# A decoder block with product-key experts: the second pass of two queues as straight code instead of loops

## The chip, the cores and the metric

The kernel runs on one core of a Trainium2 chip. The core has five engines, each with its own instruction queue: TensorE (PE), VectorE (DVE), ScalarE (ACT), GpSimd (POOL) and SyncE (SP), which only issues transfers here. They meet through semaphores. The metric is the device time of one execution in microseconds, as the median of several runs.

## The reference

One decoder block over 512 tokens of 1024 features in float32. A mixer (gated convolution and attention) comes first; then a channel mixer that picks, for each token and each of eight heads, 16 of 16384 experts:

```python
v1, i1 = lax.top_k(s1, PEER_TOPK)
v2, i2 = lax.top_k(s2, PEER_TOPK)
...
top_s, pos = lax.top_k(cand_s, PEER_TOPK)
eidx = jnp.take_along_axis(cand_i, pos, axis=-1)
g = jax.nn.softmax(top_s, axis=-1)
...
u = eu[it]
a = jax.nn.gelu(jnp.einsum('ckd,cd->ck', u, ht).astype(jnp.float32), approximate=False) * gt
return jnp.einsum('ck,ckd->cd', a.astype(ht.dtype), ev[it])
```

So each token needs 128 rows of `expert_u` and 128 rows of `expert_v`. Both tables are 64 MB.

## The kernel before

The tables are streamed in 128 chunks of 128 experts (512 KB each) and every expert is computed for every token of a half; a gate that is zero for all but the chosen experts does the selection. The tokens are two halves of 256. A first pass over `expert_u` computes the GELU of all experts for the second half and spills it to device memory; beside it the gates of the first half are built and spilled.

The second pass, the stretch of this change, takes one chunk of U and one chunk of V per step. For the first half of the tokens, TensorE multiplies U chunk e + 2 (`u_tile`, lines L1397 to L1399, 24 matmuls: float32 split into a high and a low part, three products for each of eight feature tiles) and V chunk e (`v_tile`: eight full float32 matmuls at L1664 and twelve split ones at L1671 to L1673). For the second half, GpSimd gathers the chosen rows of `expert_v` and their spilled GELUs by indirect transfers (L610, L616), and VectorE adds them up (L1343).

What a step e holds on each queue:

- TensorE, a loop of two chunks (63 iterations): V product e, then U product e + 2. The U product's result has one buffer, so the next U product waits for the GELU of the one before.
- ScalarE (`v_step`, L873): the GELU of U product e (L880, waits for `chunk_used`, and for `prod_ready` of chunk e - 3); the high part of raw U chunk e + 2 (`again_split`, L855); the high part of the gated product (`prod_hi`, L866); the high part and the copy of V chunk e + 1 (`value_take`, L861 and L862). Chunks 0 to 3 are written out, chunks 4 to 123 are a hardware loop of four chunks with 30 iterations (L897), chunks 124 to 127 are written out.
- SyncE (`v_step`, L520): the load of U chunk e + 6 into a ring of four (`load_again`, L409), as soon as VectorE has used the slot; the load of V chunk e + 4 into another ring of four (`values_load`, L416), when ScalarE and VectorE have used it; after every fourth chunk the load of the gates of the group after next (`gate_load`, L508). Chunks 0 to 7 are written out, chunks 8 to 119 are a hardware loop of eight chunks with 14 iterations (L535), chunks 120 to 127 are written out.
- VectorE and GpSimd are written out chunk by chunk: gated product (L1312), low parts (L1319, L1352, L1357), row sums; gathers.

Of the kernel before, what the change touches and what calls it, by code (L numbers as in the profile page):

```python
# [39 lines left out]
NK = 128  # L40
# [5 lines left out]
RING = 4  # L46
# [17 lines left out]
GROUP = 4  # L64
# [26 lines left out]
def build(nc, x_t, small, w_fg, sub_keys, w_ada, w_front, out_t):  # L91
# [4 lines left out]
    with ExitStack() as ctx:  # L96
# [299 lines left out]
        def _(sp):  # L396
# [6 lines left out]
            def load_again(e, s):  # L403

                if isinstance(e, int) and e < POOL_LO + RING:
                    sp.wait_ge(lo_ready, C_E + e - RING + 1)
                else:
                    sp.wait_ge(u_lo_ready, e - (POOL_LO + RING - 1))
                sp.dma_start(raw[:, s % RING, :], w_front[C_U + e]).then_inc(raw_loaded[s % RING], 16)  # L409

            def values_load(e, s):

                if not isinstance(e, int) or e >= RING:
                    sp.wait_ge(values_ready, e - (RING - 1))
                    sp.wait_ge(value_lo_ready, e - (RING - 1))
                sp.dma_start(values_in[:, s % RING, :], w_front[C_E + e]).then_inc(values_loaded[s % RING], 16)  # L416
# [90 lines left out]
            def gate_load(g, buf):  # L507
                sp.dma_start(gates[:, buf, :, :], gate_dram[g]).then_inc(gate_in[buf], 16)  # L508
# [11 lines left out]
            def v_step(e, s, chunk=True, values=True, group=None):  # L520

                if chunk:
                    load_again(e + 6, s + 6)
                if values:
                    values_load(e + 4, s + 4)
                if group is not None:
                    sp.wait_ge(prod_ready, e + 1)
                    gate_load(group, s // GROUP % 2)

            def group_after(g8, s):  # L530
                return g8 * 2 + (s // GROUP + 2) if s % GROUP == GROUP - 1 else None

            for e in range(8):
                v_step(e, e, group=group_after(0, e))
            with sp.Fori(1, NK // 8 - 1) as i:  # L535
                for s in range(8):
                    v_step(i * 8 + s, s, group=group_after(i, s))
            for e in range(NK - 8, NK):
                v_step(e, e % 8, chunk=e + 6 < NK, values=e + 4 < NK)

            for n, j in enumerate((4, 5, 6, 7, 0, 1, 2, 3)):
                sp.wait_ge(out_ready, 2 * (n + 1))
# [96 lines left out]
        def _(act):  # L639
# [178 lines left out]
            def weights_exp(pair):  # L818
                act.wait_ge(topk_done, pair + 1)
                some = slice(pair * HALF, (pair + 1) * HALF)  # L820
                a.activation(picked[:, 2, some], picked[:, 2, some], ACT.Exp).then_inc(gate_exp, 1)
# [27 lines left out]
            def again_split(e, q, s):  # L849
                act.wait_ge(raw_loaded[s], 16 * (q + (C_E // RING + 1)))  # L850
                if isinstance(e, int) and e < PAIRED:
                    act.wait_ge(chunk_used, C_E + e - RING + 1)
                else:
                    act.wait_ge(chunk_used, e + (C_E - PAIRED + 1))
                a.activation(whi[:, s % PAIRED, :], raw[:, s, :], ACT.Copy).then_inc(hi_ready, 1)  # L855

            def value_take(e, q, s):
                act.wait_ge(values_loaded[s], 16 * (q + 1))
                if not isinstance(e, int) or e >= PAIRED:
                    act.wait_ge(values_used, e - (PAIRED - 1))  # L860
                a.activation(value_hi[:, s % PAIRED, :], values_in[:, s, 0:SPLIT], ACT.Copy).then_inc(value_hi_ready, 1)  # L861
                a.activation(value[:, s % PAIRED, :], values_in[:, s, SPLIT:D], ACT.Copy).then_inc(values_ready, 1)  # L862

            def prod_hi(e, s):
                act.wait_ge(prod_ready, e + 1)
                a.activation(phi[:, s % PAIRED, :], prod[:, s % PAIRED, :], ACT.Copy).then_inc(phi_ready, 1)  # L866
# [6 lines left out]
            def v_step(e, q, s, chunk=True, take=True):  # L873

                act.wait_ge(chunk_used, e + (C_E + 1))
                if not isinstance(e, int) or e >= RING:
                    act.wait_ge(prod_ready, e - (RING - 1))
                else:
                    act.wait_ge(gelu_stored[s], 16 * (NK // RING + 1))
                a.activation(gout[:, s, :], u_again, ACT.Gelu).then_inc(gelu_done, 1)  # L880
                if chunk:
                    again_split(e + PAIRED, q + (s + PAIRED) // RING, (s + PAIRED) % RING)
                prod_hi(e, s)
                if take:
                    value_take(e + 1, q + (s + 1) // RING, (s + 1) % RING)
# [7 lines left out]
            for e in range(RING):  # L893
                v_step(e, 0, e)
                if e == 1:
                    weights_exp(1)
            with act.Fori(1, NK // RING - 1) as i:  # L897
                for s in range(RING):
                    v_step(i * RING + s, i, s)
            for e in range(NK - RING, NK):  # L900
                v_step(e, e // RING, e % RING, chunk=e + PAIRED < NK, take=e + 1 < NK)

# [844 lines left out]
```

## Time and profile before

| | |
|---|---|
| median of 3 runs | 1723.54 us (1721.83 to 1727.91) |
| profiled execution | 1720.47 us, span 1718.5 us |
| mean granted TensorE clock | 0.961 |
| PE / DVE / POOL / ACT busy | 94% / 77% / 58% / 43% of the span |
| device memory read and written | 443 MB, 258 GB/s over the span |

The span runs from the first to the last instruction of the program. "Busy" counts an engine's own work; instructions of the sequencers (registers, branches, semaphores, issuing of transfers) are not counted in it. The end of a matmul is modelled. The second pass is the last 900 us of the span.

### The profile page before, as it was taken

The page shows a single profiled execution, that of the slowest core. Times are in us where ns is not written, and L with a number is a line of the kernel's source. Part 1 is how long each engine was busy: PE and PEld are TensorE (multiplying, and loading weights), DVE is VectorE, ACT ScalarE, POOL GpSimd, SP SyncE. Part 2 cuts the span into 40 slices and gives each one's busy share as a digit, 9 for nine tenths or more (in the row PEclk, how much of TensorE's full clock was granted, in tenths as well). Part 3 has the DMA queues.
Part 4 walks back from the last instruction along what each step waited for, and adds up shares of the span by engine and source line. Part 5 has one row for each costly group of instructions (what it writes and reads, how often), then busy time and mean ns, then how long its engine had stood idle before and what let it go on. Part 6 is the DMA issues. An engine that isn't in the chain of part 4 may idle for free.

```text
span 1718.5 us, 31268 instructions
## 1 busy us (share of the span) xinstructions
PE 1608.6 (94%) x10682; PEld 1474.7 (86%) x10682; DVE 1316.9 (77%) x2271; ACT 744.1 (43%) x1248; POOL 998.5 (58%) x720
## 2 busy tenths in 40 slices
PE   5999999999999999999898998999899989988997
PEld 3786777789999999999788888998888979988897
DVE  7586657778969888799377776887677868777788
ACT  3443432335765555544434333443343434333442
POOL 4432223335887767787565566765656666656661
PEclk9899999899999999999899998999899989998999
DMA  7335446124878888898688888998888989988894
GB/s 294 114 101 168 142 134 228 62 86 122 230 225 256 257 277 278 260 296 257 232 320 298 319 321 302 350 353 313 304 321 321 341 305 348 356 294 308 328 354 160
DMA packets 175112, 444.06 MB, mean 258 GB/s; under 512 B 23112, under 2 KB 72392, under 8 KB 174928
## 3 DMA queue, kind: packets, MB, share of 16 engines
q1 hardware_dynamic: 130000, 309.04, 52.9%
q0 software_dynamic: 45056, 134.38, 21.3%
q8 instruction: 22, 0.36, 0.1%
q14 instruction: 34, 0.28, 0.1%
HBM read 407.68 MB, written 35.67 MB: 258 GB/s over the span
## 4 chain that ended last, share of the span: by engine, by line
PE 85%; DVE 5%; issue 4%; another core or an unknown queue 3%; DMA 2%; ACT 1%; DVEq 1%; SPq 0%; ACTq 0%
PE ps L1399 18%; PE ps L1397 18%; PE ps L1398 18%; PE ps L1664 12%; PE ps L1673 3%; PE ps L1672 3%; PE ps L1671 3%; DVE adasum L960 2%; PE ps L1629 2%; DMA ada<-w_ada 2%; PE ps L1517 1%; PE ps L1535 1%; PE ps L1596 1%; PE ps L1526 0%
## 5 line engine op out<-in xcount | busy, mean ns | idle before, releaser
L1397 PE MATMUL ps<-ahi,whi 128*128 128x256 f32 (+1 forms) x2320 | 699.2, 301 | 33.5 <-ACT gout L880 22.4
L1398 PE MATMUL ps<-alo,whi 128*128 128x256 f32 (+1 forms) x2320 | 694.9, 300 | 6.7 <-issue 6.6
L1399 PE MATMUL ps<-ahi,wlo 128*128 128x256 f32 (+1 forms) x2320 | 694.6, 299 | 6.7 <-issue 6.6
L575 POOL TENSOR_TENSOR wlo<-raw,whi 128x1024 fp32r<-128x1024 f32 x178 | 439.2, 2478 | 351.7 <-ACT whi L647 351.3
L1397 PEld LDWEIGHTS ps<-ahi,whi 128*128 128x128 f32 x2320 | 453.2, 195 | 49.1 <-ACT gout L880 24.3
L1398 PEld LDWEIGHTS ps<-alo,whi 128*128 128x128 f32 x2320 | 453.3, 195 | 19.4 <-issue 9.5
L1399 PEld LDWEIGHTS ps<-ahi,wlo 128*128 128x128 f32 x2320 | 452.7, 195 | 18.1 <-issue 7.0
L610 POOL DMA_INDIRECT rows<-w_stream,row_at x256 | 289.1, 1129 | 258.4 <-DVE ps L1343 178.6
L616 POOL DMA_INDIRECT coef<-gelu_spill,coef_at x256 | 256.2, 1001 | 78.0 <-issue 78.0
L1343 DVE SCALAR_TENSOR_TENSOR ps<-rows,coef,ps 128x1024 f32<-128x1024 f32 x252 | 256.8, 1019 | 11.7 <-issue 0.9
L1664 PE MATMUL ps<-prod,value 128*128 128x256 f32 x1024 | 256.1, 389 | 9.5 <-issue 9.0
L1664 PEld LDWEIGHTS ps<-prod,value 128*128 128x128 f32 x1024 | 189.5, 195 | 40.5 <-issue 19.9
L647 ACT ACTIVATE whi<-raw 128x1024 fp32r<-128x1024 f32 x176 | 185.2, 1054 | 53.6 <-DMA raw<-w_stream 29.6
L1319 DVE TENSOR_TENSOR wlo<-raw,whi 128x1024 fp32r<-128x1024 f32 x126 | 154.4, 1225 | 44.2 <-ACT whi L855 32.4
L861 ACT ACTIVATE value_hi<-values_in 128x512 fp32r<-128x512 f32 x128 | 80.7, 630 | 222.6 <-remote 150.9
L1671 PE MATMUL ps<-phi,value_hi 128*128 128x256 f32 x512 | 170.6, 333 | 4.3 <-issue 4.2
L880 ACT ACTIVATE gout<-ps 128x256 f32<-128x256 f32 x128 | 48.8, 381 | 279.3 <-remote 156.7
L1673 PE MATMUL ps<-phi,value_lo 128*128 128x256 f32 x512 | 147.0, 287 | 4.8 <-issue 4.7
L1672 PE MATMUL ps<-plo,value_hi 128*128 128x256 f32 x512 | 147.4, 288 | 4.2 <-issue 4.0
L1312 DVE TENSOR_TENSOR prod<-gout,gates 128x256 f32<-128x256 f32 x128 | 54.1, 423 | 124.5 <-ACT gout L880 67.3
L855 ACT ACTIVATE whi<-raw 128x1024 fp32r<-128x1024 f32 x128 | 134.3, 1049 | 0.1
L1352 DVE TENSOR_TENSOR value_lo<-values_in,value_hi 128x512 fp32r<-128x512 f32 x128 | 87.7, 685 | 44.9 <-ACT value_hi L861 32.2
(222 smaller groups left out, 2004.3 us busy)
## 6 DMA issues: line engine op xcount, KB each, us to landing
raw<-w_stream SPq DMA_DIRECT2D x304, 512.0 KB
values_in<-w_stream SPq DMA_DIRECT2D x128, 512.0 KB
ada<-w_ada SPq DMA_DIRECT2D x48, 512.0 KB, 5.5
gelu_spill<-gout SPq DMA_DIRECT2D x128, 128.0 KB, 4.0
gate_spill<-gblock SPq DMA_DIRECT2D x8, 2048.0 KB, 8.9
gates<-gate_spill SPq DMA_DIRECT2D x32, 512.0 KB
rows<-w_stream,row_at POOLq DMA_INDIRECT x256
coef<-gelu_spill,coef_at POOLq DMA_INDIRECT x256
```

Of the source, the lines that this page charges most:

```text
L575: g.tensor_tensor(wlo[:, s, :], raw[:, s, :], whi[:, s, :].bitcast(F32), ALU.subtract)\
L610: g.indirect_dma_start(rows[slot][:, :], None, w_front.rearrange("c p n -> (c p) n"), bass.IndirectOffsetOnAxis(row_at[:, t * P + n:t * P ...
L616: g.indirect_dma_start(coef[:, t, n:n + 1], None, gelu_dram.rearrange("e p (t o) -> (e p t) o", o=1), bass.IndirectOffsetOnAxis(coef_at[:, ...
L647: a.activation(whi[:, slot, :], raw[:, slot, :], ACT.Copy).then_inc(hi_ready, 1)
L1343: last = v.scalar_tensor_tensor(total, row[:, some], factor, so_far, ALU.mult, ALU.add)
L1397: mm(out, shi, mhi, start=n == 0, stop=False)
L1398: mm(out, shi, mlo, start=False, stop=False)
L1399: last = mm(out, slo, mhi, start=False, stop=n == len(pairs) - 1)
L1664: last = mm(out, value[:, slot, column(j - DK // 2)], prod[:, slot, :], start=False, stop=final, skip_group_check=True)
L1671: mm(out, vh, phi[:, slot, :], start=False, stop=False, skip_group_check=True)
L1672: mm(out, vh, plo[:, slot, :], start=False, stop=False, skip_group_check=True)
L1673: last = mm(out, vl, phi[:, slot, :], start=False, stop=final, skip_group_check=True)
```

## The change

Both loops are taken out, and the same chunk functions are called with a Python number for every chunk from the first to the last. The order of the work on each queue, the waits and the transfers stay the same. `group_after` is rewritten for plain chunk numbers: after chunks 3, 7, ... 119 it gives groups 2 to 31, as before.

```diff
-            def group_after(g8, s):
-                return g8 * 2 + (s // GROUP + 2) if s % GROUP == GROUP - 1 else None
-
-            for e in range(8):
-                v_step(e, e, group=group_after(0, e))
-            with sp.Fori(1, NK // 8 - 1) as i:
-                for s in range(8):
-                    v_step(i * 8 + s, s, group=group_after(i, s))
-            for e in range(NK - 8, NK):
-                v_step(e, e % 8, chunk=e + 6 < NK, values=e + 4 < NK)
+            def group_after(e):
+                return e // GROUP + 2 if e % GROUP == GROUP - 1 and e < NK - 2 * GROUP else None
+
+            for e in range(NK):
+                v_step(e, e % 8, chunk=e + 6 < NK, values=e + 4 < NK, group=group_after(e))
...
-            with act.Fori(1, NK // RING - 1) as i:
-                for s in range(RING):
-                    v_step(i * RING + s, i, s)
-            for e in range(NK - RING, NK):
+            for e in range(RING, NK):
                 v_step(e, e // RING, e % RING, chunk=e + PAIRED < NK, take=e + 1 < NK)
```

## Rows read from the trace of the kernel before

**Rows 1.** The page's head: the span, and each engine's busy time.
```profile
span 1718.5 us, 31268 instructions
PE 1608.6 (94%) x10682; PEld 1474.7 (86%) x10682; DVE 1316.9 (77%) x2271; ACT 744.1 (43%) x1248; POOL 998.5 (58%) x720
```

**Rows 2.** Chain that ended last, 1220 to 1260 us: start, duration, work.
```profile
1230.73 1.73 PE ps L1664 x8
...
1248.84 1.73 PE ps L1664 x8
```

**Rows 3.** Stretches: length, busy (instructions) of PE, PEld, DVE, ACT, POOL, PEclk, DMA, GB/s.
```profile
817.40:1704.60 887.20, 818.47 (x5566) 769.11 (x5565) 657.62 (x923) 355.01 (x636) 544.00 (x511) 0.95 0.86 315
829.50:855.60 26.10, 18.25 (x89) 15.81 (x89) 7.26 (x13) 6.32 (x12) 14.97 (x15) 0.80 0.51 194
...
1262.00:1272.00 10.00, 6.79 (x43) 6.46 (x42) 4.53 (x8) 3.18 (x7) 3.30 (x4) 0.83 0.65 232
1456.60:1481.50 24.90, 24.57 (x177) 23.42 (x177) 19.40 (x29) 11.31 (x22) 17.52 (x16) 1.00 0.96 354
1568.60:1622.90 54.30, 54.30 (x398) 52.40 (x397) 45.98 (x64) 24.45 (x44) 38.23 (x36) 1.00 0.96 348
```

**Rows 4.** Timeline, 1261 to 1268 us: start, duration, instruction, [idle before it <- releaser].
```profile
1261.66 0.61 ACT L862 ACTIVATE value<-values_in 128x512 f32<-128x512 f32 x1
...
1266.85 0.38 ACT L880 ACTIVATE gout<-ps 128x256 f32<-128x256 f32 x1 [4.57 <-remote]
...
1267.28 0.58 PE L1397 MATMUL ps<-ahi,whi 128*128 128x256 f32 x1 [3.21 <-ACT gout L880]
```

**Rows 5.** Waits of PE, 817.4 to 1704.6 us: us in total, times, longest.
```profile
PE ps L1397 <- ACT gout L880: 21.9, 8, 3.2
PE ps L1397 <- issue: 10.3, 12, 4.0
```

**Rows 6.** Timeline of ScalarE, 824 to 837 us.
```profile
829.75 0.61 ACT L862 ACTIVATE value<-values_in 128x512 f32<-128x512 f32 x1
836.35 0.38 ACT L880 ACTIVATE gout<-ps 128x256 f32<-128x256 f32 x1 [5.99 <-remote]
```

**Rows 7.** Timeline of ScalarE, 1664 to 1697 us.
```profile
1677.48 0.38 ACT L880 ACTIVATE gout<-ps 128x256 f32<-128x256 f32 x1 [1.67 <-PE ps L1399]
...
1683.52 0.38 ACT L880 ACTIVATE gout<-ps 128x256 f32<-128x256 f32 x1 [1.67 <-PE ps L1399]
...
1689.56 0.38 ACT L880 ACTIVATE gout<-ps 128x256 f32<-128x256 f32 x1 [1.67 <-PE ps L1399]
```

**Rows 8.** Sequencer instructions of L877, L865, L897, L535: count, ns min/median/max, first and last.
```profile
L877 ACTq ALU_OP  x90: 35/35/35, 850.7 to 1671.4; - x90
L865 ACTq ALU_OP  x120: 35/35/35, 851.0 to 1677.6; - x120
L897 ACTq COMPARE_BRANCH  x30: 40/45/45, 871.2 to 1680.8; - x30
L535 SPq COMPARE_BRANCH  x14: 2/45/45, 928.5 to 1657.8; - x14
```

**Rows 9.** Timeline of SyncE, 838 to 841 us and 1268 to 1272 us.
```profile
838.97 0.33 SPq L409 DMA_DIRECT2D raw<-w_stream  x1
839.39 0.38 SPq L416 DMA_DIRECT2D values_in<-w_stream  x1
...
1269.60 0.33 SPq L409 DMA_DIRECT2D raw<-w_stream  x1
1270.18 0.33 SPq L416 DMA_DIRECT2D values_in<-w_stream  x1
```

**Rows 10.** The page's groups: busy, mean ns of one | idle before.
```profile
L855 ACT ACTIVATE whi<-raw 128x1024 fp32r<-128x1024 f32 x128 | 134.3, 1049 | 0.1
```

**Rows 11.** Instruction packets (packets, MB): 817.4 to 1704.6 us, then 1456.6 to 1481.5.
```profile
q14 instruction: 13, 0.11, 0.0%
q14 instruction: 2, 0.02, 0.2%
```

## The prediction

> **What bounds the kernel now.** I read the page first, then its chain of waits, then the second pass by stretches, and last the rows of the engines that the change touches. The page [rows 1] gives PE 94% of a span of 1718.5 us. The profiled execution took 1720.47 us (1.97 outside the span); the median of the three timed runs is 1723.54, 3.07 more, and they spread over 6.1 us. So 0.3% (5.2 us) is about what a measurement of this kernel can tell from no change.
>
> The changed code runs from the first V product at 817.4 us to the last at 1704.6 us, 887.2 us for 127 steps of one chunk. Undisturbed, a step is 6.04 us: eight L1664 matmuls open each step, at 1230.73 and three steps later at 1248.84, 18.11 us [rows 2]. 127 x 6.04 = 767 us, so about 120 us of the pass are lost. The stretch table shows how, in its first line [rows 3]: PE is idle for 887.2 - 818.5 = 68.7 us, and a granted clock of 0.95 costs about 5% of 818, some 41 us; together 110 of the 120. The loss is not even: 1568.6 to 1622.9 us is nine steps in 54.3 us, PE without a gap, clock 1.00 and the DMA engines 96% busy, with SyncE and ScalarE inside their loops.
>
> Where it is lost, I read one disturbed step. ScalarE ends its value copy at 1262.28 us, stands idle for 4.57 us, and starts the GELU at 1266.85; PE's next U product had waited 3.21 us for that GELU [rows 4]. Over the stretch around it (1262 to 1272 us) the granted clock is 0.83 [rows 3], so between full speed and the lower of its two levels (2.4 and 1.2 GHz) about a third of 10 us was at the lower one, which costs half of it, 1.7 us. A disturbed step is thus about 3.2 + 1.7 = 4.9 us longer. PE's own list of waits has eight at L1397 on the GELU (21.9 us) and twelve with no releaser shown (10.3 us) [rows 5]; the other idle time is scattered inside the products, where PE waits for nothing that the edit touches.
>
> The question is whether the loops make the GELU late. The strongest row against it: in the first four chunks ScalarE runs straight code already, and SyncE in the first eight. There, too, the value copy begins at 829.75, takes 0.61, and the GELU starts only at 836.35, after 5.99 us idle [rows 6]; the two steps from 829.5 to 855.6 us took 26.1 us instead of 12.1 [rows 3]. The largest disturbance at the pass's start is in code of the form that the change gives to the rest. And at the end, where ScalarE leaves its loop, the GELUs at 1677.48 (loop), 1683.52 and 1689.56 (straight) are 6.04 us apart each time, each 1.67 us after the copy before it [rows 7]: straight code doesn't change the step by a hundredth.
>
> **The change part by part.**
>
> *ScalarE, removed.* Per four-chunk iteration: one COMPARE_BRANCH (30 x 45 ns = 1.4 us), an ALU_OP ahead of three of the four GELUs (L877, 90 x 35 ns = 3.2 us), one in each chunk for phi (L865, 120 x 35 ns = 4.2 us) [rows 8], and like rows at L875 (90), L850 and L858 (60 each) and two at the loop's head (30 each). That is some 510 instructions of about 37 ns, 19 us of the sequencer. They lie beside ScalarE's own work and its idle time: it is busy for 355 of the 887 us [rows 3]. Only the L877 one can stand between PE's finished U product and the GELU. On the path it is where PE really waits for a GELU: 20 waits [rows 5] x 3/4 of the chunks x 35 ns = 0.5 us, twice that if the step to the next instruction costs as much again. I take 1 us of gain. Ends: 0, and 90 x 70 ns = 6.3 us if every GELU were on the path.
>
> *SyncE, removed.* In the loop the values load is issued 0.58 us after the raw load (1269.60, 1270.18), in straight code 0.42 us (838.97, 839.39) [rows 9]; so 0.16 us of register work per load goes, on an engine that mostly waits for a slot, and 14 branches. No row says that a load is late: over 128 splits of raw chunks ScalarE was idle 0.1 us [rows 10]. The ring of four gives each load several steps of lead against 0.16 us. I take 0. Ends: 112 x 0.16 = 18 us gain if every values load were on the path; as much lost if loads that start sooner delay the row gathers that share the engines, which run at 86% over the pass [rows 3].
>
> *Moved past queues.* The order of loads on SyncE's queue, their waits and their sizes stay; no wait is added. The group loads (28) stay behind the same product. GpSimd's gathers are paced by VectorE and get nothing new ahead of them.
>
> *Added: straight code to be fetched.* ScalarE gets 120 chunks x 8 instructions (five ACTIVATEs, three waits), SyncE 112 x 3 + 28: 1324. In the pass before, 13 instruction packets of 0.11 MB came [rows 11]; VectorE and GpSimd, the two already straight, ran 923 + 511 instructions there without their waits [rows 3], so about 110 to a packet (estimate) and 12 packets more. 0.1 MB beside 279 MB is nothing as traffic. As a stall: in 1456.6 to 1481.5 us two packets came, and PE was busy for 24.57 of 24.90 us [rows 3, 11]. I take 0. Upper end: each of 12 fetches makes a disturbed step, 12 x 4.9 = 59 us; no row bears that out. A gain is excluded, since fetches are only added.
>
> Sum: 1720.47 - 1 = 1719.5 us against the profiled execution; with the 3.07 us by which the median stands above it, 1722.5 us. Nothing is late next: PE stays the bound, with the same disturbed steps.
>
> The trace shows 44 back edges (30 and 14) but only 13 instruction packets in the whole pass, and VectorE and GpSimd have to account for those [rows 8, 11]: a branch back brings no fetch here. The Trainium skill (Runtime: NRT & Kernel Launch, Instruction fetch mechanics) says that a taken branch whose target lies outside the two-page window forces a fetch and a stall, and that kernels therefore prefer full unrolling. [...]
>
> **The rivals.**
>
> *A, the register work and back edges are on the path (faster).* For it: ScalarE's longest idle stretches end at the GELU [rows 4]. Against it: the same stretch in straight code [rows 6] and the unchanged step at the loop's exit [rows 7]. Time: the 6.3 us of the GELUs and two of some 20 disturbed steps less, 2 x 4.9 us: 1723.5 - 16 = about 1707 us. The branches alone are 1.4 us.
>
> *D, the back edges of ScalarE fetch code (much faster).* 30 stalls of a disturbed step's 4.9 us would be 147 us, more than the whole loss; so it could give back at most the 120 us: 1603 us. Against it: 13 packets for 44 back edges [rows 8, 11]. [...]
>
> *B, the fetches (slower).* ScalarE has about 1.7 us to spare per step [rows 7], so a code fetch that is not there in time and takes longer delays the GELU, and PE's next U product behind it. It decides from that 1.7 us on. For it: DMA engines at 96% in good stretches [rows 3]. Against it: two fetches in 24.90 us without harm [rows 11]. If three of 12 hit: 15 us, 1737 us.
>
> *C, the pattern of disturbed steps falls otherwise.* The steps are lost when engines, gathers and loads meet in some way that I can't derive; moving each load by 0.16 us can deal them anew, either way. Two or three more or fewer: 10 to 15 us, 1710 or 1735 us.
>
> **How the numbers follow.** Forecast 0.46, A 0.17, D 0.02, B 0.11, C 0.24 (0.14 to the fast side, 0.10 to the slow). Faster by over 0.3%: 0.17 + 0.02 + 0.14 = 0.33; slower: 0.11 + 0.10 = 0.21; within: 0.46. The forecast's own range is 1717 to 1728. For 8 in 10 it has to take in most of A, B and C: 1706 to 1736; the far ends of 18 and 59 us and D are left out.
>
> **What would show it.** Right: the steps' 6.04 us stays, PE's idle time in the pass stays near 69 us and the clock near 0.95; the 510 ScalarE and the SyncE register rows are gone; about 25 instruction packets in the pass instead of 13; GELU waits on ScalarE as long as before. Wrong for A: PE's waits at L1397 fall to a few. Wrong for B: ScalarE or SyncE idle before an instruction whose semaphore had long risen. C would show as the same kinds of disturbed step in another number. A time outside 1706 to 1736 us would make the reading wrong that the lost 120 us don't come from the two loops.

## The result: 1.6% faster, outside the range, and the profile after

| | before | changed |
|---|---|---|
| median (runs) | 1731.35 us (10) | 1702.79 us (10) |
| lowest to highest | 1716.02 to 1742.54 us | 1692.63 to 1709.62 us |
| profiled execution, span | 1720.47, 1718.5 us | 1703.50, 1701.4 us |
| mean granted TensorE clock | 0.961 | 0.968 |

The ratio is 0.9843, with a 95% interval of 0.9805 to 0.9881. The forecast was 1722.5 us (1706 to 1736), no change. The ratios here and below leave out runs over 1.5% above the fastest of their kernel, which cuts deep where a kernel spreads widely (before ran from 1704.96 to 1752.97 us in 35 later runs), so medians of all runs stand beside them.

The head of the changed kernel's page, against [rows 1], has 1066 instructions less and a span 17.1 us shorter.

```profile
span 1701.4 us, 30202 instructions
PE 1598.3 (94%) x10682; PEld 1469.4 (86%) x10682; DVE 1314.3 (77%) x2271; ACT 746.4 (44%) x1248; POOL 998.9 (59%) x720
```

The second pass of the changed kernel, in the columns of [rows 3]; the stretch ends 1.2 us behind the start of the last V product (1686.2 us):

```profile
812.60:1687.40 874.80, 813.28 (x5570) 767.78 (x5568) 655.87 (x923) 356.47 (x634) 539.64 (x511) 0.96 0.87 319
```

From the first V product to the last the pass takes 873.6 us where [rows 3] has 887.2; PE is idle for 61.5 us of the stretch instead of 68.7. An undisturbed step is the same 6.04 us as in [rows 2]; four of them, in the chain of waits:

```profile
1216.33 1.73 PE ps L1656 x8
...
1240.49 1.73 PE ps L1656 x8
```

So the step was not made shorter; fewer of them are disturbed. From the starts of the steps: before, 21 of the 127 were over 1.3 us too long (107.3 us in all) and 24 more by 0.04 to 1.3 us (15.7 us); after, 20 (105.4 us) and 14 (4.0 us). In this pair most of the gain in the pass lies in the small disturbances; the pass also starts 4.8 us sooner, and what follows it takes 1.3 us longer. A single profile is one draw from a wide spread; the section on why the prediction was wrong compares all of them.

PE's waits in the pass, against [rows 5] (L1389 is the former L1397):

```profile
PE ps L1389 <- issue: 12.1, 7, 4.0
PE ps L1389 <- ACT gout L875: 9.5, 5, 4.2
```

Together 21.6 us in 12 waits, where there were 32.2 us in 20. SyncE's loads, against [rows 9], are 0.43 us apart, where straight code before had 0.42, and the instruction packets of the pass, against [rows 11], are 23 instead of 13:

```profile
1275.48 0.33 SPq L409 DMA_DIRECT2D raw<-w_stream  x1
1275.91 0.38 SPq L416 DMA_DIRECT2D values_in<-w_stream  x1
```

```profile
q14 instruction: 23, 0.19, 0.1%
```

### The profile page after: what moved, and what is told of

The parts are those of the page before. It is cut to its first block, busy times and chain, and to the rows that moved or that the text cites. A ratio compares the mean times of both kernels' runs of the same rounds, so it can differ in the third digit from the quotient of the medians.

```text
span 1701.4 us, 30202 instructions
## 1 busy us (share of the span) xinstructions
PE 1598.3 (94%) x10682; PEld 1469.4 (86%) x10682; DVE 1314.3 (77%) x2271; ACT 746.4 (44%) x1248; POOL 998.9 (59%) x720
## 4 chain that ended last, share of the span: by engine, by line
PE 49%; issue 26%; POOL 16%; another core or an unknown queue 4%; DVE 2%; ACT 1%; DMA 1%; POOLq 0%; DVEq 0%; SPq 0%; ACTq 0%; PEldq 0%
POOL wlo L570 16%; PE ps L1656 12%; PE ps L1389 8%; PE ps L1391 8%; PE ps L1390 8%; PE ps L1665 4%; PE ps L1664 3%; PE ps L1663 3%; DVE adasum L952 1%; PE ps L1458 1%; DMA gelu_spill<-gout 1%; DMA xt<-x_t 0%; DVE xt L1374 0%; ACT value L857 0%
## 5 line engine op out<-in xcount | busy, mean ns | idle before, releaser
L1389 PE MATMUL ps<-ahi,whi 128*128 128x256 f32 (+1 forms) x2320 | 699.3, 301 | 23.2 <-issue 12.5
L1389 PEld LDWEIGHTS ps<-ahi,whi 128*128 128x128 f32 x2320 | 453.8, 196 | 38.5 <-issue 15.7
L605 POOL DMA_INDIRECT rows<-w_stream,row_at x256 | 284.8, 1112 | 247.2 <-DVE ps L1335 169.3
L1656 PE MATMUL ps<-prod,value 128*128 128x256 f32 x1024 | 248.3, 383 | 6.6 <-issue 6.3
L875 ACT ACTIVATE gout<-ps 128x256 f32<-128x256 f32 x128 | 48.9, 382 | 282.0 <-remote 135.4
L807 ACT ACTIVATE gout<-ps 128x256 f32<-128x256 f32 x125 | 48.0, 384 | 158.3 <-PE ps L1391 158.0
```

What stands on the lines that cost most here:

```text
L605: g.indirect_dma_start(rows[slot][:, :], None, w_front.rearrange("c p n -> (c p) n"), bass.IndirectOffsetOnAxis(row_at[:, t * P + n:t * P ...
L1389: mm(out, shi, mhi, start=n == 0, stop=False)
L1656: last = mm(out, value[:, slot, column(j - DK // 2)], prod[:, slot, :], start=False, stop=final, skip_group_check=True)
```

## Experiments

Five groups of kernels ran after the first result, each beside the kernel before; the changed kernel itself ran only in groups 2 and 3. Edits are shown against the changed kernel. The times differ between groups (before: 1731 us at the first result, then 1730, 1753, 1721, 1726 and 1746 by its medians), so kernels are compared within one group.

The theories, as the expectations name them: **N**, every sequencer instruction in the pass costs, on whatever engine; **L**, the earlier loads; **A**, the GELU's register work on the path (rival A); **B**, the fetch of code (rival B); **S**, the reading of semaphores; **G**, GpSimd's gathers.

**One queue at a time** (group 1). SyncE alone, and ScalarE alone:

```diff
 # e1: as the change for SyncE; ScalarE keeps
+            with act.Fori(1, NK // RING - 1) as i:
...
 # e2: as the change for ScalarE; SyncE keeps
+            with sp.Fori(1, NK // 8 - 1) as i:
```

> SyncE's second pass is straight code as in the changed kernel, ScalarE keeps its loop of four. Theory N (number): each sequencer instruction of any engine adds to something that all engines share while the transfers are near their limit, and the gain goes with the number taken out. The changed profile has 31268 - 30202 = 1066 instructions less, 28.6 us for the medians 1731.35 and 1702.79; SyncE's part is 1045 - 397 = 648 of some 1070 in the second pass, so about 17 us under the kernel before. Theory L (loads): values loads that are issued 0.16 us sooner make the gain: all of it here, about 28 us. Theory A (rival A of the prediction, the GELU's register work on the path): nothing here, within 5 us of before.

> ScalarE's second pass is straight code, SyncE keeps its loop of eight. Theory N: 1432 - 1012 = 420 instructions less in the second pass, about 11 us under the kernel before. Theory L: nothing, within 5 us. Theory A: all of it, about 28 us.

Measured, before at a median of 1729.94 us in 35 runs: SyncE alone 1721.59 us (12 runs; ratio 1.0022, 0.998 to 1.0064), ScalarE alone 1709.78 us (12 runs; 0.996, 0.9919 to 1.0001). By the medians that is 8 and 20 us. L had expected all of the gain from SyncE, A all of it from ScalarE, and N 17 and 11 us. The shares don't follow the number: 645 instructions gave 8 us, 421 gave 20. By the ratios neither is clear of no change. The changed kernel didn't run in this group, and elsewhere its gain was 14 to 29 us, so ScalarE alone may hold all of it here, as A has it. Inconclusive.

**Instructions put back without a function** (groups 1 and 2). Waits on semaphores that rose at the start of the kernel; two of them make one instruction.

```diff
 # e3, SyncE's v_step, ahead of the raw load's wait
+                for n in range(24):
+                    sp.wait_ge((small_in, x_in)[n % 2], 16)
...
 # e4, SyncE, between the raw load and the values load: range(8)
...
 # e6, ScalarE's v_step, ahead of the GELU's waits: range(8)
```

> The changed kernel with 24 waits on semaphores that rose long ago at the head of each of SyncE's 128 steps, 1536 sequencer instructions more; SyncE stands idle there, waiting for the next free slot, so no load is issued later by it unless the pads outlast that idle time (12 instructions of 17 ns). Theory N: 1536 against the 1066 that were taken out, so the gain is gone and more: 1702.8 + 41 = about 1744 us, slower than the changed kernel by 2%. Theories L and A: no change against the changed kernel, 1698 to 1708 us.

> The changed kernel with eight waits on semaphores that rose long ago between the raw load and the values load of each of SyncE's steps: 512 sequencer instructions more, and each values load (and gates load) is issued some 0.15 to 0.25 us later, about as late as in the loop. Theory L: the gain is gone, about 1730 us. Theory N: 512 of 1066, 14 us slower than the changed kernel, about 1716 us. Theory A: no change, 1698 to 1708 us.

> The changed kernel itself, beside the next three and the kernel before. Every theory: about 28 us under the kernel before, 1700 to 1708 us, if that difference is the kernel's and not the chip's.

> The changed kernel with eight waits on semaphores that rose long ago (four instructions) at the head of each of ScalarE's 128 steps, ahead of the GELU's own wait, where ScalarE is idle in most steps: 512 sequencer instructions more. Theory N (each sequencer instruction costs, whatever engine runs it; 28.6 us for 1066 is 27 ns each): 14 us slower than the changed kernel, and at least half of that. Theory A (the GELU's register work lies on the path): pads that end before U's product does cost nothing, within 5 us of the changed kernel.

Group 1: e3 1726.16 us (ratio to before 1.0025, 0.9979 to 1.0072), e4 1723.69 us (1.0039, 0.9999 to 1.008). The changed kernel didn't run in that group, so they show only that both are back near before; three times the pads (1536 against 512) cost 2.5 us more, so here, too, the time doesn't follow the number. Group 2 has it: changed 1738.23 us, before 1752.57 (0.993, 0.9901 to 0.996; 14 us less, half of the first result), with ScalarE's pads 1749.67 us (1.0006, 0.997 to 1.0042). 512 instructions ahead of a wait took 11 us of the 14 away. ScalarE's list of waits has it idle there in 99 of the 128 steps, so that speaks for N and against A, whose prices hang on the path.

**TensorE written out, and pads on GpSimd** (group 2).

```diff
 # e7
-            with pe.Fori(0, NK // PAIRED - 1) as i:
-                for s in range(PAIRED):
-                    v_tile(i * PAIRED + s, s)
-                    again(i * PAIRED + (s + PAIRED), s)
+            for e in range(NK - PAIRED):
+                v_tile(e, e % PAIRED)
+                again(e + PAIRED, e % PAIRED)
...
 # e8, fetch_row
+                for k in range(12):
+                    pool.wait_ge((small_in, x_in)[k % 2], 16)
```

> The changed kernel with TensorE's second pass written out too, 126 chunks in place of 63 iterations of two. Theory N: 252 ALU_OP, 63 FUSED_REGOPS and 63 COMPARE_BRANCH go, 378 instructions, some 10 us faster than the changed kernel. Rival B of the prediction (fetches of straight code cost): TensorE's code grows by some 5000 matmuls with their weight loads, over 600 KB by the size of the 16 KB packets, so tens of instruction packets more while the transfers are near their limit; slower than the changed kernel by 10 us or more if a late packet stops TensorE.

> The changed kernel with twelve waits on semaphores that rose long ago (six instructions) ahead of each of GpSimd's 256 row gathers: 1536 sequencer instructions more, on an engine that neither change nor loads touch. Theory N: as with the pads on SyncE, 20 to 40 us slower than the changed kernel. If only SyncE's and ScalarE's own instructions matter (theories L and A): within 5 us of the changed kernel, as long as the gathers aren't late by it.

e7: 1731.97 us (0.9894, 0.9848 to 0.9939), 6 us under the changed kernel by the medians. Its page counts 66 packets on the queue q8 where the changed kernel's has 22, 44 fetches of 16 KB more in the pass; rival B's price, a disturbed step of 4.9 us for each fetch, would be 216 us. So B's price falls. e8: 1858.87 us (1.0608, 1.0553 to 1.0664), 121 us over the changed kernel, far more than the 20 to 40 that N gave. The gathers didn't come late by it: GpSimd still waited for VectorE, and VectorE, where it adds the gathered rows, hardly waited at all. From the lists of waits, GpSimd's in e8 and in the changed kernel, then VectorE's in e8:

```profile
POOL rows L607 <- DVE ps L1337: 325.8, 55, 8.8
```

```profile
POOL rows L605 <- DVE ps L1335: 169.3, 58, 7.3
```

```profile
DVE ps L1337 <- issue: 0.9, 2, 0.4
```

**Fewer waits, and pads without a semaphore** (group 3).

```diff
 # e9, v_tile: VectorE has done this before the low part of the product
-                            pe.wait_ge(value_lo_ready, e + 1)
...
 # e9, u_tile, second pass
-                    pe.wait_ge(u_lo_ready, e - (NK + POOL_LO - 1))
...
 # e9, ScalarE: v_step (e >= RING) and again_split (e >= PAIRED)
-                    act.wait_ge(prod_ready, e - (RING - 1))
-                    act.wait_ge(chunk_used, e + (C_E - PAIRED + 1))
...
 # e9, SyncE: values_load, but for the last two
-                    sp.wait_ge(value_lo_ready, e - (RING - 1))
...
 # e10: e9 and e7 together
...
 # e12, SyncE's v_step, ahead of the raw load's wait
+                with sp.Fori(0, 5) as turn:
+                    pass
```

> The changed kernel without waits that another wait on the same queue already implies: on TensorE the one for the V chunk's low part and the one for U's low part (VectorE has done both before the low part of the gated product, for which TensorE waits), on ScalarE the ones for the old gated product and for U's old product, on SyncE the one for the V chunk's low part. About 250 + 250 + 120 = 620 EVENT_SEMAPHORE rows less in the second pass, nothing else is changed. Theory N, at the 10 to 27 ns for each instruction that the runs so far gave: 6 to 17 us faster than the changed kernel. Theories L and A, and the fetch of code: within 5 us of the changed kernel.

> The kernel with fewer waits, with TensorE's second pass written out too: about 1000 sequencer instructions less than the changed kernel. Theory N: 10 to 27 us faster than the changed kernel, the fastest of all. If TensorE's own gain came from something else than the number, the two gains needn't add.

> The changed kernel with an empty hardware loop of five turns at the head of each of SyncE's 128 steps: register and branch instructions, about 12 for each step and 1500 in all, no semaphore in them, where SyncE is idle. Theory N (any sequencer instruction): as the pads of waits there, 15 to 40 us slower than the changed kernel. Theory S (only the reading of semaphores costs): within 5 us of the changed kernel.

> The changed kernel itself, for the other three of this call: 0.4 to 1.9% under the kernel before, as the two runs so far.

Before 1721.28 us; changed 1706.70 us (0.9842, 0.9752 to 0.9933); e9 1684.59 us (0.9778, 0.9727 to 0.9829); e10 1688.03 us (0.9802, 0.9745 to 0.9858); e12 1728.37 us (1.0003, 0.9957 to 1.005). 626 instructions less, each one a wait that was already met (254 on TensorE, 250 on ScalarE, 122 on SyncE), give 22 us by the medians, and the undisturbed step stays 6.04 us; 1408 register and branch instructions on SyncE, ahead of its wait for a free slot, cost 22 us. So it is not S alone. A has no price for e12. L would need late loads, but every values load in the traces of before, changed, e4 and e12 is issued at least 15.7 us before ScalarE reads it, and these edits move its issue by about half a microsecond at most. e10 shows no further gain. How far each got shows in one stretch of the profiles, 820 to 1580 us, by the matmuls that PE did in it (44 to a step): before, changed, e9 and e12 in turn.

```profile
820.00:1580.00 760.00, 694.16 (x4689) 649.71 (x4689) 554.15 (x778) 299.63 (x535) 472.82 (x446) 0.95 0.87 317
```

```profile
820.00:1580.00 760.00, 701.27 (x4786) 661.79 (x4785) 566.10 (x795) 304.66 (x544) 479.54 (x453) 0.95 0.88 322
```

```profile
820.00:1580.00 760.00, 703.93 (x4903) 670.57 (x4902) 578.47 (x810) 314.19 (x560) 503.00 (x463) 0.96 0.89 330
```

```profile
820.00:1580.00 760.00, 688.75 (x4626) 645.46 (x4624) 544.32 (x765) 293.92 (x525) 462.90 (x441) 0.94 0.85 314
```

These are 106.6, 108.8, 111.4 and 105.1 steps; a pass without loss would do 125.8. The changed kernel of this group (e13) did 4829 matmuls, 109.8 steps. The profiled executions of e9 and e12 lie 10 us above their kernels' medians, so these counts give the order and not the size.

**Not the bytes** (group 4).

```diff
 # f1, fetch_row; VectorE adds the half twice
-                g.indirect_dma_start(rows[slot][:, :], None, ...
+                g.indirect_dma_start(rows[slot][:, 0:D // 2], None, ...
...
 # f2: f1 with the pads of e3
...
 # e11, fetch_row, ahead of the slot's wait
+                with pool.Fori(0, 2) as turn:
+                    pass
...
 # f4: the pads of e3 in SyncE's u_step, the first pass
```

> The changed kernel with the row gathers cut to the first half of each row (512 of 1024 features; VectorE adds that half twice, so the second half of the tokens' result is left out for the other features). The pass moves some 67 MB less of 279 MB. Theory N with a shared limit (instructions cost only while the transfers are near theirs): most of the 106 us lost in the pass go, 1610 to 1650 us. If the loss is only a matter of the number of instructions: within 10 us of the changed kernel.

> The same with the 24 waits at the head of each of SyncE's steps (1536 instructions). Theory N with a shared limit: within 5 us of the kernel with half rows, since nothing is near its limit. Theory N without one: 20 to 30 us slower than that kernel, as with whole rows.

> The changed kernel with an empty hardware loop of two turns ahead of each of GpSimd's 256 row gathers, some 1300 to 1500 register and branch instructions in place of the 1536 waits that cost 120 us there. Theory N (any instruction, any engine, about 10 to 28 ns): 15 to 40 us slower than the changed kernel, so the rest of the 120 us came from the waits themselves on GpSimd. Theory S (semaphore reads by GpSimd cost): within 5 us. If a sequencer instruction on GpSimd costs more than elsewhere, whatever it does: 80 us or more.

> The changed kernel with the 24 waits at the head of each of SyncE's 128 steps of the first pass instead, where DMA engines are 85% busy and PE loses nothing (255.9 of 257 us busy). Theory N with a shared limit: within 5 us of the changed kernel. Theory N without one: 15 us or more slower.

Before 1725.83 us. f1 1702.49 us (0.9849, 0.9793 to 0.9906), 23 us under before where the changed kernel had given 14 to 29, with far less to move. f2 1733.66 us (1.0037, 0.9985 to 1.009), 31 us over f1. The two in the same stretch:

```profile
820.00:1580.00 760.00, 699.14 (x4788) 661.28 (x4787) 564.91 (x794) 308.22 (x548) 485.75 (x454) 0.95 0.70 247
```

```profile
820.00:1580.00 760.00, 696.30 (x4680) 653.03 (x4679) 550.96 (x774) 298.20 (x533) 471.56 (x444) 0.93 0.69 240
```

At a DMA share of 0.70 and 247 GB/s PE did 4788 matmuls, as with 0.88 and 322 GB/s (4786). My theory that transfers near their limit make the instructions dear falls: it had expected 1610 to 1650 us for f1. e11: 1735.42 us (1.006, 1.0019 to 1.0101), slower than before by 10 us though it has all of the change. With the change's 14 to 29 us, its 1280 register instructions cost 24 to 38 us (an estimate, since the changed kernel didn't run in this group): somewhat more than those on SyncE, and only part of e8's 121 us, so there the waits on GpSimd cost more than other instructions do. f4: 1713.54 us (1682.63 to 1716.77, four runs, no ratio): too wide for its time to tell. Its profile has PE busy for 256.38 of 257 us from 555 to 812 us, in the padded first pass, so the pads cost PE nothing in that stretch:

```profile
555.00:812.00 257.00, 256.38 (x2136) 256.05 (x2134) 231.01 (x324) 134.87 (x212) 192.51 (x79) 1.00 0.88 274
```

**GpSimd's gathers** (group 5). The second pass has 512 of them, half of rows, half of one coefficient for each of 128 tokens; the first pass has none.

```diff
 # g1, fetch_coef
+                if n % COEFS:
+                    return
...
 # g2: g1, and fetch_row for one of the two tokens of a step only
+                if t:
+                    return
```

> The changed kernel with a quarter of GpSimd's coefficient gathers (one expert in four; the others' coefficients are zero, so the second half's tokens are left with a quarter of their experts). 192 gathers and some 12,000 small packets less, hardly any bytes. Theory N alone: 192 instructions at 10 to 28 ns, 2 to 5 us faster than the changed kernel. Theory G (what is short is something that GpSimd's gathers use much of, and other engines' instructions wait for): 30 us or more faster than the changed kernel.

> The same, and one row gather in two left out as well (both tokens of a step add the same row): 320 of the 512 gathers are gone. Theory G: most of the 106 us lost in the second pass go, 1620 to 1650 us. Theory N alone: 320 instructions, 3 to 9 us faster than the changed kernel.

Before 1745.92 us (11 runs). g1 1600.99 us (1599.2 to 1602.88, 6 runs; 0.9156, 0.911 to 0.9203), g2 1599.26 us (0.9138, 0.909 to 0.9185). Theory G holds, by far more than its 30 us: leaving out 192 gathers of 4-byte elements takes the whole loss away, in g2 as in g1 (1620 to 1650 us was expected for g2). In both, three experts in four are missing from the second half's result. The gathers weren't late for anyone: in the changed kernel VectorE waits 0.9 us in all where it adds the rows, and its list of waits names no gather.

```profile
DVE ps L1335 <- issue: 0.9, 2, 0.4
```

It isn't N's count of instructions: g1's page has 30011, 191 less than the changed kernel's, some 7 us at 35 ns each. In the stretch from 820 to 1580 us PE does 5516 matmuls, 125.4 steps of the 125.8 that 6.04 us allow; the clock is 1.00, and the DMA engines are busier than in any kernel above (0.96).

```profile
820.00:1580.00 760.00, 757.67 (x5516) 730.41 (x5515) 652.62 (x914) 352.65 (x628) 347.22 (x315) 1.00 0.96 365
```

It isn't the number of packets either. GpSimd's queue in the same stretch (packets, MB), changed, f1 and g1:

```profile
q0 software_dynamic: 39407, 116.50, 42.2%
```

```profile
q0 software_dynamic: 25224, 58.49, 23.6%
```

```profile
q0 software_dynamic: 38629, 133.22, 46.0%
```

For each step that is 362, 232 and 308 packets: f1 has the fewest and all of the loss. (g1's page has 6144 packets less on this queue than the changed kernel's, not the 12,000 of the expectation.) What is left is the number of gathers, or of their 4-byte elements, or GpSimd's time in issuing them (busy for 347 instead of 480 us of the stretch); g2 had nothing more to give, since g1 is at PE's own time. No run tells these apart.

What goes with them can be seen in the traces. In the disturbed step of [rows 4] the U product is behind PE, which opens the next V product at 1260.76:

```profile
1260.76 1.89 PE L1664 MATMUL ps<-prod,value 128*128 128x256 f32 x8
```

The GELU waits for the semaphore that the last matmul of that U product raises, and starts at 1266.85, 5.9 us after that matmul's modelled end. In before 17 of the 128 GELUs of the pass start over 4 us behind their product, in the changed kernel 18, in e8 44, in g1 and g2 none.

## Why the prediction was wrong

**The step that failed** is the costing of the removed register work by the path: "They lie beside ScalarE's own work and its idle time", with 1 us of gain for ScalarE, and for SyncE "I take 0". Together these two terms measured 28.6 us (14.3 and 14.6 in groups 2 and 3); alone, by the medians, 20 for ScalarE and 8 for SyncE, neither clear of no change. The prediction counted 510 rows on ScalarE; 421 is what the page lost, since 90 waits more stand in straight code. Off the path as most of them are, instructions cost all the same. Taking 626 out gave 22 us (e9), adding 512, 1408 and 1536 without a function took 11, 22 and 31 (e6, e12, f2): 15 to 35 ns for each, against durations of 35 to 50 ns that were thought hidden. At 1066 instructions that is 16 to 37 us, and the change gave 14 to 29. It is a range and not a rate: ScalarE's 421 gave more than SyncE's 645.

The profiles agree, by the starts of the steps. Disturbances of 0.04 to 1.3 us add up to 16 us in before, to 13 to 22 us in each of the kernels with pads in the pass (e3, e4, e6, e11, e12, f2), to 4 to 13 in the changed kernel's three and to 3 or 4 in e9 and e10. The larger ones add up to between 85 us (e10) and 139 us (the changed kernel in group 2), with less order. e8 is the exception: 6 us and 257.

**The cover that wasn't one.** Idle time of SyncE didn't hide e12's instructions. A sign that the engines share something stood in the trace of before and was not looked for. The timeline of before from 1207 to 1213 us, PE and SyncE's queue:

```profile
1208.60 0.01 SPq L416 DMA_DIRECT2D values_in<-w_stream  x1
1208.63 0.28 PE L1399 MATMUL ps<-ahi,wlo 128*128 128x256 f32 x1 [1.04 <-issue]
...
1209.33 0.69 SPq L508 DMA_DIRECT2D gates<-gate_spill  x1
1209.35 0.19 PEld L1398 LDWEIGHTS ps<-alo,whi 128*128 128x128 f32 x1 [0.51 <-issue]
...
1210.06 0.28 PE L1398 MATMUL ps<-alo,whi 128*128 128x256 f32 x1 [1.02 <-issue]
...
1210.78 0.28 PE L1397 MATMUL ps<-ahi,whi 128*128 128x256 f32 x1 [0.32 <-issue]
1211.50 0.37 PE L1398 MATMUL ps<-alo,whi 128*128 128x256 f32 x1 [0.44 <-issue]
```

Two queues start together twice, at 1208.60 and 1208.63 and at 1209.33 and 1209.35, and PE goes on at 1210.06, 1210.78 and 1211.50: steps of 0.72 to 0.73 us. It is so all over the pass of before: where PE starts again after more than 0.2 us of idle time within 2.5 us of another such start, 39 times, the two are about 0.7, 1.4 or 2.1 us apart. I had put this idle time of PE aside: "PE waits for nothing that the edit touches". The edit touches no semaphore of it; that it loads what PE waits for is what the experiments suggest, and no trace shows it.

**What was right.** The step stayed 6.04 us. Straight code had the same disturbance at the pass's start [rows 6], so the loops don't cause them; the wrong turn was to read from this that they don't add to them. The loads' 0.16 us went as forecast. The fetches came in the forecast number (23 for 25) and no loss came with them (nor with e7's 44 more), so rival B falls. Rival D falls, too: the back edges had brought no fetch, and a time near its 1603 us came only with fewer gathers (g1). Rival A has the nearest time, 1707 us; that is luck, as e6 and e12 show a cost for which its mechanism has no place, though how the change's own gain divides between the queues, and whether a part of it lay on A's path, isn't shown. Rival C had nothing but chance in it; the differences in e9, e12 and f2 go one way, with the number.

**The range.** The three runs before spread over 6.1 us; 35 in another group spread over 48. A time with this much loss in it varies between groups, too, on one chip as well (before took 1725.83 us in group 4 and 1745.92 in group 5, both on one chip), and the change gave 28.6, 14.3 and 14.6 us by the medians of its three groups. 1706 to 1736 us was too narrow for that alone.

**Open.** What the shared thing is, and what of the gathers fills it. That it is the gathers that make the other instructions dear is suggested by f4 alone: no run put pads into g1's kernel. Every run here has its span and its clock on record, so whether an instruction or gather itself or its being recorded makes the load can't be told either. A version that gathers several coefficients with one instruction wasn't tried.

## What to carry to other kernels

Where PE shows idle time with no releaser, look whether other queues stop and start at the same moments, and whether a semaphore is acted on long after the work that raises it. If so, test whether the instructions of the other engines in that stretch cost time, also those ahead of a wait: put some in without a function, and take some out. What can go first is the register work of loops, and waits that another wait on the same queue implies (e9 is 2.2% faster than the kernel before, and 22 us under the changed one). Before that, look for many small indirect gathers: here 192 of 512 stood for 145 us against the kernel before (g1), and the change itself had given 14 to 29 of them.

## What the runs showed of the hardware that wasn't expected

- Sequencer instructions on another engine, ahead of a wait, slow TensorE's work: 15 to 22 ns each in the second pass, with semaphores in them (e6, f2) or without (e12). In the first pass, which has no gathers, PE lost nothing by them (busy for 256.38 of 257 us in f4).
- Waits that are already met cost most on GpSimd: 1536 of them 121 us (e8), where 1536 on SyncE cost 31 (f2 against f1).
- A semaphore that a matmul raises was acted on over 4 us after the modelled end of that matmul in 17 of 128 steps of before, and in none of g1.
- Half the bytes of the row gathers, 0.70 instead of 0.88 DMA share, left the gain at 23 us, within the 14 to 29 of the changed kernel (f1: 1702.49 us), while 192 gathers of 4-byte elements fewer gave 145 us against the kernel before (g1), and there the transfers ran at 365 GB/s with PE at its own pace.
